# Moving the modulation dot products and two operand sums of a fused two-block kernel to other places of VectorE's order

**Profile.** The page is one execution under the profiler, slowest core; times in us unless marked ns, Lnnn a source line. Parts: engine busy times, 40 slices in busy tenths (PEclk is TensorE's granted clock), DMA queues, the critical chain, the costliest instruction groups (busy, mean ns, idle before and its releaser), DMA issues.

```text
span 2257.5 us, 27653 instructions
## 1 busy us (share of the span) xinstructions
PE 2168.5 (96%) x10908; PEld 1782.2 (79%) x10908; DVE 1309.8 (58%) x1869; ACT 827.6 (37%) x1345; POOL 625.0 (28%) x324
## 2 busy tenths in 40 slices
PE   8998899999999999999999999999999999999998
PEld 6874588889989898775678878877788888888756
DVE  6987577777787778797756522246232344432172
ACT  4323425424334143524442222232263222334652
POOL 0000003232323233100244444442224444423402
PEclk9999999999999999999999999999999999989999
DMA  8312240233232423313334332333222333311301
GB/s 320 106 35 86 75 139 30 89 128 92 94 113 75 137 72 129 98 38 105 109 109 142 91 103 88 105 95 90 81 65 85 102 94 95 92 56 56 108 11 56
DMA packets 64209, 214.19 MB, mean 95 GB/s; under 512 B 7120, under 2 KB 10832, under 8 KB 62928
## 3 DMA queue, kind: packets, MB, share of 16 engines
q1 hardware_dynamic: 61632, 206.57, 28.8%
q10 hardware_dynamic: 2448, 5.85, 0.8%
HBM read 210.30 MB, written 2.10 MB: 94 GB/s over the span
## 4 chain that ended last, share of the span: by engine, by line
PE 83%; DVE 9%; ACT 3%; issue 3%; POOL 1%; DMA 1%; POOLq 0%; DVEq 0%; ACTq 0%
PE prod L753 58%; PE prod L818 6%; PE misc L818 4%; PE misc L837 2%; PE prod L926 1%; PE prod L1006 1%; DVE modw L2042 1%; PE prod L1061 1%; PE prod L974 1%; PE misc L1240 1%; PE misc L913 1%; DVE conv_acc L2344 1%; PE misc L1085 1%; PE prod L890 1%; DVE stat L2275 1%
## 5 line engine op out<-in xcount | busy, mean ns | idle before, releaser
L729 POOL TENSOR_TENSOR wlo<-ring,whi 128x1024 fp32r<-128x1024 f32 (+4 forms) x244 | 507.1, 2079 | 1338.6 <-ACT whi L1334 1338.6
L753 PE MATMUL prod<-operand_hi,whi 128*128 128x512 f32 (+1 forms) x1440 | 523.1, 384 | 11.3 <-POOL operand_lo L702 5.3
L753 PE MATMUL prod<-operand_lo,whi 128*128 128x512 f32 (+1 forms) x1440 | 511.5, 376 | 0.0
L753 PE MATMUL prod<-operand_hi,wlo 128*128 128x512 f32 (+1 forms) x1440 | 510.7, 375 | 0.0
L1334 ACT ACTIVATE whi<-ring 128x1024 fp32r<-128x1024 f32 (+4 forms) x270 | 251.6, 932 | 530.8 <-PE prod L753 507.8
L753 PEld LDWEIGHTS prod<-operand_hi,whi 128*128 128x128 f32 x1440 | 258.6, 189 | 74.5 <-issue 10.2
L753 PEld LDWEIGHTS prod<-operand_hi,wlo 128*128 128x128 f32 x1440 | 258.7, 189 | 50.3
L753 PEld LDWEIGHTS prod<-operand_lo,whi 128*128 128x128 f32 x1440 | 258.9, 189 | 49.7 <-issue 2.2
L753 PE MATMUL prod<-hidden_hi,whi 128*128 128x512 f32 (+1 forms) x528 | 189.8, 359 | 8.4 <-DVE hidden_lo L2153 5.5
L753 PE MATMUL prod<-hidden_lo,whi 128*128 128x512 f32 (+1 forms) x528 | 189.1, 358 | 0.0
L753 PE MATMUL prod<-hidden_hi,wlo 128*128 128x512 f32 (+1 forms) x528 | 188.1, 356 | 0.0
(11 more groups left out here) (386 smaller groups left out, 3643.0 us busy)
## 6 DMA issues: line engine op xcount, KB each, us to landing
ring<-in_w SPq DMA_DIRECT2D x224, 512.0 KB, 3.6
modw<-in_wmod SPq DMA_DIRECT2D x68, 512.0 KB, 3.7
ring<-in_w SPq DMA_DIRECT2D x32, 384.0 KB, 3.5
ring<-in_w SPq DMA_DIRECT2D x32, 320.0 KB, 3.0
mod_pair<-in_wpair SPq DMA_DIRECT2D x8, 1024.0 KB, 17.1
ring<-in_wmod SPq DMA_DIRECT2D x12, 512.0 KB, 4.6
dft<-in_dftx SPq DMA_DIRECT2D x8, 512.0 KB, 5.1
resid<-in_xt SPq DMA_DIRECT2D x4, 768.0 KB, 7.5
```

What stands on the lines that cost most here:

```text
L729: nc.gpsimd.tensor_tensor(wlo_of(j)[:, 0:w], ring[PLACE["panel", j] % RING][:, 0:w], whi_of(j)[:, 0:w].bitcast(F32), ALU.subtract).then_in ...
L753: mm = pe.matmul(G[b][:, t0:t0 + tn], w[:, k * P:(k + 1) * P], a[:, t0:t0 + tn], start=(i == 0 and q == 0), stop=(i == g.kc - 1 and q == 2))
```

**Starting point.**

| | us |
|---|---|
| three runs, median | 2256.45 (2250.81 to 2259.27) |
| profiled execution, own time | 2259.27 |
| its span | 2257.5 |
| PE busy in the span | 2168.5 (96%) |
| VectorE (DVE) busy | 1309.8 (58%) |
| ScalarE (ACT) busy | 827.6 (37%) |
| GpSimd (POOL) busy | 625.0 (28%) |
| the chain that ended last | PE 83%, DVE 9%, ACT 3%, issue 3%, POOL 1%, DMA 1% |
| granted TensorE clock, mean | 0.981 |

**Reference program.**

```python
mod = jnp.split(sc @ w_mod[l] + b_mod[l], 6, axis=-1)        # w_mod[l]: 1024 x 6144
shift1, scale1, gate1, shift2, scale2, gate2 = [m[:, None, :] for m in mod]
...
x = x + gate1 * mix                                  # mix = concat(attn, four, conv, pool) @ w_o
xn = rms_norm(x, g2) * (1 + scale2) + shift2
a, g = jnp.split(xn @ w_ffn_in, 2, axis=-1)
x = x + gate2 * ((silu(a) * g) @ w_ffn_out)
```

**Patch.** Steps 40 to 71 (32, before 40 to 75) now lie in layer 0's feed-forward net: none beside the last unit of a quarter or beside panel 7 of an output product; one beside the second unit of quarters 1 and 2 each; seven beside each output product, in buffers 4 and 6 in turn (before eight, with buffer 4 for panels 0, 2, 4, 6 and 7, and six in the last quarter). The four steps that leave go to layer 1: eight instead of seven between the attention pairs and eight instead of five beside the output product `wout1`, panel 7 included. Places and conditions of the loads follow. The two operand sums of unit 0 and their low parts move from between the unit's products to the end of plain panel 3, ahead of the mod there and of the unit. One low part of the next unit (`sum_low(q, i + 8)`) moves ahead of the unit's second product sum.

```diff
--- before.py
+++ after.py
@@ -120,7 +120,7 @@
 MOD_PE = 16
 MOD_RING = 28
 MOD_WOUT = 40
-MOD_NEXT = 76
+MOD_NEXT = 72
 MOD_LATE = 88
 MOD_ALL = 96
 
@@ -130,13 +130,13 @@
 
     at = [(GEMM["fin00"].j0 + p, 4) for p in (1, 3)]
     for q in range(4):
-
-        at.append((unit_panel(q, units_of(q)[-1]), 4))
-        at += [(GEMM[f"fout0{q}"].j0 + p, 6 if p in (1, 3, 5) else 4) for p in range(8 if q < 3 else 6)]
+        if q in (1, 2):
+            at.append((unit_panel(q, units_of(q)[1]), 4))
+        at += [(GEMM[f"fout0{q}"].j0 + p, 4 + 2 * (p % 2)) for p in range(7)]
     assert len(at) == MOD_NEXT - MOD_WOUT
 
-    at += [(GEMM["wout1"].j0 - 1, 5 - i % 2) for i in range(7)]
-    at += [(GEMM["wout1"].j0 + p, 4 + p % 2) for p in range(5)]
+    at += [(GEMM["wout1"].j0 - 1, 4 + i % 2) for i in range(8)]
+    at += [(GEMM["wout1"].j0 + p, 4 + p % 2) for p in range(8)]
     at += [(GEMM["fin10"].j0 + p, 5 + p % 2) for p in range(4, 12)]
     return at
 
@@ -160,13 +160,12 @@
             at = GEMM["fin00"].j0 + 3
         elif own == 6 and MOD_AT[before - MOD_WOUT][0] < j - 2 if before is not None else own == 6:
             at = j + 2
-        elif MOD_NEXT <= k < MOD_NEXT + 7:
-            at = GEMM["wout1"].j0 + min(2 * (k - MOD_NEXT), 3)
-        elif MOD_NEXT <= k < MOD_LATE:
-            at = GEMM["wout1"].j0 + 4 + k - MOD_NEXT - 7
+        elif MOD_NEXT <= k < MOD_NEXT + 8:
+            at = GEMM["wout1"].j0 + 3
+        elif k < MOD_LATE and k >= MOD_NEXT:
+            at = GEMM["wout1"].j0 + 4 + k - MOD_NEXT - 8
         else:
             at = MOD_AT[before - MOD_WOUT][0] + 4
-        at = max([at, *out])
         out.setdefault(at, []).append(k)
     assert sum(out.values(), []) == sorted(sum(out.values(), [])) and list(out) == sorted(out)
     return out
@@ -640,7 +639,7 @@
 
                         q = next(q for q in range(4) if MOD_AT[k - MOD_WOUT][0] <= last(f"fout0{q}"))
                         sp.wait_ge(h_lo, CHUNKS[0, q] + QUARTER[q])
-                    elif k == MOD_NEXT + 1:
+                    elif k == MOD_NEXT:
 
                         sp.wait_ge(rope_done, 8)
                 elif k == MOD_WOUT:
@@ -1389,7 +1388,7 @@
                         if idx == 0:
                             if u == first and q:
 
-                                act.wait_ge(mod_step, mods_done(max(MOD_WOUT + m for m, (j, own) in enumerate(MOD_AT) if own == 6 and j < fout)))
+                                act.wait_ge(mod_step, mods_done(max(MOD_WOUT + m for m, (j, _) in enumerate(MOD_AT) if j < fout and j <= last(f"fout0{q - 1}"))))
 
                             wait(act, half_ready, 2 * u - 2)
                             nc.scalar.activation(P1t[u % 2][:, :], a, ACT.Copy).then_inc(unit_copied, 1)
@@ -1405,10 +1404,6 @@
                             high(fout)
                         if i0 + idx == count - 1:
                             high(fout + 1)
-                        if u == 0 and idx == 0:
-                            operand_sum(XH[:, 0:4, HN:NT], UA[:, :, 0:HN])
-                        elif u == 0 and idx == 2:
-                            operand_sum(TH[2], UB[:, :, 0:HN])
                         if idx == 0 and u > first:
                             hidden_half(u - 1, 0)
                         elif idx == 3:
@@ -1721,6 +1716,8 @@
                             half_weights(0, 1)
                         elif g.name == "fin00" and p == 3:
                             half_weights(0, 3)
+                            operand_sum(XH[:, 0:4, HN:NT], UA[:, :, 0:HN])
+                            operand_sum(TH[2], UB[:, :, 0:HN])
 
                     if l or q == 0:
                         stage(g.name, silu, hidden_high, panels=None if l else range(PLAIN_FIRST))
@@ -2154,20 +2151,15 @@
 
                     last_weight_sum(q, u)
                     sum_low(q, i + 4)
-                    if u == 0:
-                        operand_sum_low(2, XL[:, 0:4, HN:NT], UA[:, :, 0:HN], XH[:, 0:4, HN:NT])
                     sum_low(q, i + 5)
-                    if u == 0:
-
-                        dve.wait_ge(h_lo, 2)
-                        operand_sum_low(3, TL[2], UB[:, :, 0:HN], TH[2])
                     if more:
 
                         weight_sums(q, u + 1)
                     product_sum(1, 4, 1, P1t[u % 2], P1t[u % 2], b)
+                    if more:
+                        sum_low(q, i + 8)
                     product_sum(2, 2, 3, C22t, U4t, c)
                     if more:
-                        sum_low(q, i + 8)
                         sum_low(q, i + 9)
                     mod_beside(unit_panel(q, u))
                     product_sum(3, 6, 3, U4t, U4t, d)
@@ -2431,7 +2423,7 @@
                 def behind(i, l=l):
                     if l == 0 and 2 <= i <= 8:
                         ring_mod(MOD_PE + 3 + i)
-                    elif l == 1 and i < 7:
+                    elif l == 1:
                         own_mod(MOD_NEXT + i)
 
                 mixers(l, beside, behind)
@@ -2445,7 +2437,7 @@
 
                 if l == 0:
                     own_mod(MOD_RING)
-                gated_add(f"wout{l}", l, segs, 16, beside_wout if l == 0 else lambda p: p < 5 and own_mod(MOD_NEXT + 7 + p), (width, W[0], W[1]))
+                gated_add(f"wout{l}", l, segs, 16, beside_wout if l == 0 else lambda p: own_mod(MOD_NEXT + 8 + p), (width, W[0], W[1]))
                 dve.wait_ge(mod_step, mods_done((MOD_WOUT, MOD_LATE)[l] - 1))
                 modulation(l, 1)
                 freed(dve, last(f"wout{l}"))
@@ -2476,6 +2468,10 @@
                             sum_low(0, 1)
                         elif g.name == "fin00" and p == 3:
                             sum_low(0, 2)
+                            operand_sum_low(2, XL[:, 0:4, HN:NT], UA[:, :, 0:HN], XH[:, 0:4, HN:NT])
+
+                            dve.wait_ge(h_lo, 2)
+                            operand_sum_low(3, TL[2], UB[:, :, 0:HN], TH[2])
                         mod_beside(j)
                     if l == 0:
                         halves(q)
```

**Predicted.** TensorE was taken as full in layer 0's feed-forward net except at seams between quarters, where it waits for VectorE. Savings of 14.5 us less 1.8 and 1.5 us: about 11 us net, to 2245 us, range 2236 to 2256.

**Outcome.** Slower: a run takes 0.89% more time than it did.

| | before | after |
|---|---|---|
| median, us | 2257.86 (2250.81 to 2259.99) | 2276.11 (2275.66 to 2278.45) |
| ratio after to before | | 1.0089 (1.0064 to 1.0112) |
| profiled span, us | 2257.5 | 2277.2 |
| PE busy, us | 2168.5 | 2172.2 |
| DVE busy, us | 1309.8 | 1302.7 |

What follows compares the result with a forecast made beforehand.

Steps and rivals of the forecast that it cites:

- the side of the forecast's sum that stands against the change: Mods in new places: about 1.8 us at `wout1`, 1.5 us for those beside second units and between the attention pairs.
- The gain at the seams between quarters: Layer 0's feed-forward net: 5 of 5.5 us of hidden-value waits and about 6 of 9.9 us for `value_late` go.
- The slowed products: Layer 0's feed-forward net: products run slower for a moment after a stall; fewer stalls give an estimated 2 us back.
- The moved operand sums: Quarter 0's first unit, longest wait 4.1 us: operand sums and mod only change order on VectorE, saving perhaps 1.5 us.
- strongest way to a slower kernel: Unit 0's fifth product delayed, later mods hold the in-order queue, panels late: savings eaten, 2268 us; chance of slower 0.09.
- The mods beside the second units: Layer 0's feed-forward net: put at 1.5 us together with the eighth mod between layer 1's attention pairs.
- The eighth one: Eighth mod between layer 1's attention pairs: put at 1.5 us together with the mods beside the second units.
- The mod beside panel 7 of `wout1`: Between last residual add and last sum of squares: two passes of about 1.2 us, less ScalarE's square, add about 1.8 us.

**Why the prediction was wrong.**

The forecast was 2245 us, between 2236 and 2256 us, and faster; the kernel took 2276.11 us, 0.89% more than before. What failed is the side of the forecast's sum that stands against the change: it held 3.3 us for mods in new places and nothing for two new waits. These two waits are the main cause, and each was shown by undoing or doing it alone. First, the load of the first mod in layer 1's attention fell behind a wait in the in-order load queue. Doing only that to the kernel before raised its time by 0.70% (2270.09 us). Second, one low part of the next unit's weights was put ahead of a product sum that TensorE waits for. Putting only that back in the changed kernel brought it from 1.0089 to 1.0037 of the time before. With both undone the rest of the change is 0.18% faster than before (2253.23 us, 0.9973 to 0.9992).

- **The gain at the seams between quarters came in the size of the forecast, in part by luck.** The forecast saw the mods of the last panel and the last unit holding VectorE, and put 13 us on their removal with the slowed products that follow a stall. From the last unit's `value_late` (the sum that a unit's seventh product waits for) of one quarter to the first unit's of the next, three seams took 203.9 us before, 193.4 us after, and 190.2 us with the two costs undone, 13.7 us less. With these undone, TensorE's waits for a quarter's hidden values fell from 5.5 to 0.9 us, and those for `value_late` at the first units of quarters 1 to 3 from 5.8 us to none. But one reading was wrong: the forecast took the 3.65 us that a load holds on the chain of waits for time that VectorE stood. VectorE did other work for most of them and stood 1.40 us there (its timeline before), and 4.7 us in four waits for such loads in all:

```profile
521.00 1.29 DVE L2042 CUSTOM_DVE_ANT_0 mod_junk<-modw,silu_c,par 128x1024 bf16<-128x1024 f32 x1 [1.40 <-DMA modw<-in_wmod]
```

- **The slowed products were put too low.** The term held 2 us. Over layer 0's feed-forward net TensorE had the lower of its two clock levels (granted clock 0.5, 1.2 GHz) for 17.1 us before and for 6.8 us with the two costs undone; at half speed the difference is worth 5 us at most, by an estimate from these two numbers.
- **The moved operand sums gained nothing.** The term held 1.5 us. From the last plain pair to unit 0's `value_late` it was 17.72 us before and 17.82 us with the two costs undone: the wait only moved. ScalarE now makes two operand sums of 1.47 us each ahead of its copy of the unit's first product, and TensorE's third product waits for that copy (waits of TensorE after), while the wait for `value_late` there went from 4.1 us to 3.1 us after and 1.7 us with the two costs undone:

```profile
PE prod L817 <- ACT first_product L1394: 3.5, 1, 3.5
```

- **The order inside the unit was left out.** The forecast did not price the low part that moved ahead of the second product sum. This low part waits for ScalarE's rounding of the weights, which comes after ScalarE's copy of TensorE's fifth product, so the sum behind it started 1.65 us after that copy instead of 0.60 us. That was more than TensorE's slack: the inner units went from 14.56 to 15.13 us. Behind the second units of quarters 1 and 2, which have a mod, the next `value_late` came after 16.41 and 15.13 us, against 14.05 us with the old order, and the 1.3 us between these two go with the granted clock (0.90 against 1.00), not with the order. TensorE's waits for this sum went from four to sixteen, and were three with the old order back. Over layer 0's feed-forward net it ate the whole gain: 506.12 us before, 506.21 us after, 495.42 us with the low part back.
- **The queue was named, but with the wrong victim and no price in the sum.** The forecast's strongest way to a slower kernel had late mods holding the queue so that panels come late. What came late was the first mod's own load: it moved from ahead of the queue's wait for the last input panel to behind it and behind four table loads and two panels. VectorE, in program order, stood 12.74 us, and the softmax scaling behind it held TensorE 11.2 us. Issued early again, the same step in the same buffer waited no longer, and the stretch fell from 214.82 to 203.43 us.
- **The mods beside the second units were too cheap.** All mods in the middle and the eighth one in the attention were put at 1.5 us. With the old order in the unit, each of the two units with a mod took 17.90 us against 14.56 us, and the next was 0.5 us shorter: 2.8 us each, 5.7 us in all. The eighth one shows no cost: with the two costs undone the stretch that holds it took 200.29 us, against 200.68 us before.
- **The mod beside panel 7 of `wout1` was priced about right, its neighbours were left out.** The forecast held 1.8 us for it, and it put 1.58 us between the last residual add and the last sum of squares. But from the first residual add to the norm's first product the stretch went from 42.51 to 45.98 us, 3.5 us. With mods at panels 5 and 6 as well, VectorE no longer waits for TensorE at the end: before, it idled 1.36 us ahead of the last residual add; after, it went on without idle, and reached that add 0.9 us later. The last 1.0 us stand behind the sum of squares, beside a granted clock of 0.50. A mod there takes more than two passes of 1.2 us: its first pass took 3.03 us while GpSimd split weights, and 1.27 us for panel 7, when GpSimd was done.

The Trainium skill says, in "SBUF — State Buffer", section "Who interferes with whom", that a VectorE instruction with two inputs in SBUF contends with a GpSimd instruction that reads SBUF, that the shared ports are an exclusive lock, and that the order of issue decides which of the two blocks. The trace agrees: a GpSimd split ran from 1153.66 us for 2.40 us, and the mod's pass that began at 1154.11 us took 3.03 us, to 1.08 us behind the split's end; a pass that began at 342.29 us, ahead of a split at 342.44 us, kept its 1.28 us.

**What to carry to other kernels.**

When work is moved, follow its load as well: find every wait of the issuing queue between the load's old and new place, and ask when the consumer will be ready. Within a loop that keeps TensorE full, find the one instruction of another engine that TensorE waits for last, and count what stands ahead of it in that engine's order; half a microsecond there is paid in every turn. Here the busy time hardly changed, and only the waits and the period of one unit told the cost. Look at the granted clock of a stretch before its time is put down to the order of instructions: two units with the same order differed by 1.3 us, along with their granted clock.

**What the runs showed of the hardware.**

In the traces before and after, a pass of a mod on VectorE took 1.27 us alone and up to 3.41 us when it began during one of GpSimd's splits of weights; all passes of more than 1.5 us overlapped a split, and passes of 1.27 to 1.29 us beside one began ahead of it. So a step's cost depends on its place.

A wait cost TensorE more than the profile's idle time shows. At 436.01 us after the change the idle time is 0.30 us, and the period of the units there is 0.57 us longer than before, at a granted clock of 1.00.

The granted clock after a wait is not the same each time: after waits of 2.64 and 2.61 us at the same place of quarters 1 and 2, its mean up to the next unit's sum was 0.90 and 1.00 in the changed kernel, and after waits of 2.64 and 2.65 us 0.81 and 0.90 in the kernel with the load issued early.
